# Two-layer hybrid decoder: where the compressed attention branch gets its gate, who squares the attention heads, and the order of the work around them

### Which function is being tuned?

```python
p_cmp = _masked_softmax(sc, cmp_end[None, :] <= t[:, None])
o_cmp = jnp.einsum('bgrqc,bgcd->bgrqd', p_cmp, v_cmp)
...
g = jax.nn.sigmoid(gates.astype(jnp.float32))
out = g[..., 0:1] * unchunk(o_c) + g[..., 1:2] * unchunk(o_s) + g[..., 2:3] * unchunk(o_w)
...
# mixer of one layer
mixed = _head_rmsnorm(jnp.concatenate([conv_out, attn_out], -1), head_norm_g[i])
x = _layer_norm(ALPHA * x + mixed @ w_out[i], ln1_g[i], ln1_b[i])
u = _causal_dwconv(x @ w_up[i], ffn_conv_w[i]) + ffn_conv_b[i]
```

### Which lines change?

The compressed branch becomes og 4 and 5 of `combine`, which multiplies its output in PSUM and adds it; its probabilities get only the mask of visible blocks before the transposes. VectorE squares the heads, and ScalarE's squares go. The squares of the second pair of convolution channels (`mean_squares`, `copy_squares`, roots) come behind the compressed softmax, the splits of units 19 and 20 come before the low parts of the transposed heads, and TensorE's products change places.

```diff
-O_READY = [2, 6, 8, 12]
+O_READY = [2, 6, 8, 12, 13, 14]
...
@@ ScalarE
-                roots_high(L, 1)
                 act.wait_ge(max_done, N_ATT * L + 13)
                 flat = probs[0][:, 0:TT * NH * NBLK]
                 nc.scalar.activation(flat, flat, ACT.Exp, scale=SCALE).then_inc(exp_done, 1)
+                roots_high(L, 1)
                 split_hi(act, L, 20)
                 mix_conv(L, 1)
-                for t in range(TT):
-                    square_heads(L, t)
...
@@ VectorE
             def combine(L, og, chain):
-                br, t = og // 2, og % 2
-
-                dve.wait_ge(exp_done, N_ATT * L + O_READY[og])
+                br, t = (0, 1, 2)[og // 2], og % 2
+
+                if br < 2:
+                    dve.wait_ge(exp_done, N_ATT * L + O_READY[og])
...
-                o = bank[2][:].rearrange("p (h d) -> p h d", h=NH)
+                o = bank[2 if br < 2 else CMP_BANK[t]][:].rearrange("p (h d) -> p h d", h=NH)
...
-            def head_squares(L, t):
-
-                dve.wait_ge(att_sq, 2 * L + t + 1)
-                V.tensor_reduce(mstat[:, t, :], part[:, t, :].rearrange("p (h d) -> p h d", h=NH), AX.X, ALU.add).then_inc(att_ss, 1)
+            def head_squares(L, t, chain):
+
+                chain.wait()
+                chain.mark(V.tensor_tensor(part[:, 1, :], acc[:, t, :], acc[:, t, :], ALU.mult))
+                chain.wait()
+                V.tensor_reduce(mstat[:, t, :], part[:, 1, :].rearrange("p (h d) -> p h d", h=NH), AX.X, ALU.add).then_inc(att_ss, 1)
...
-                copy_squares(L, 1)
                 copy_pT(L, 11)
...
-                roots_low(L, 1)
                 dve.wait_ge(exp_done, N_ATT * L + 13)
...
-                factors_cmp(L, chain)
                 for t in range(TT):
-                    ins = V.tensor_tensor(sc[:, t].rearrange("p (i g) c -> p i g c", g=NG),
-                                          sc[:, t].rearrange("p (i g) c -> p i g c", g=NG),
-                                          coef[:, 2, t].rearrange("p (g i) -> p i g", g=NG).unsqueeze(3)
-                                          .to_broadcast([P, NPAIR, NG, NBLK]), ALU.mult)
+                    ins = V.tensor_tensor(sc[:, t], sc[:, t], bcast(cst[:, C_M01 + NBLK * t:C_M01 + NBLK * (t + 1)], 1,
+                                                                    [P, NH, NBLK]), ALU.mult)
                 ins.then_inc(cmp_p, 1)
+                copy_squares(L, 1)
+                copy_pT(L, 12)
                 combine(L, 3, chain)
-                copy_pT(L, 12)
+                combine(L, 4, chain)
+                roots_low(L, 1)
+                head_squares(L, 0, chain)
                 normalise_conv(L, 1)
-                for t in range(TT):
-                    add_cmp(L, t, chain)
-                head_squares(L, 0)
+                combine(L, 5, chain)
                 mix_conv_low(L, 1)
-                head_squares(L, 1)
-                for t in range(TT):
-                    scale_heads(L, t)
+                head_squares(L, 1, chain)
+                split_lo(V, L, 19)
+                scale_heads(L, 0)
+                scale_heads(L, 1)
+                split_lo(V, L, 20)
                 for t in range(TT):
                     dve.wait_ge(mix_hi, 12 * L + 8 + 4 * t)
                     for j in range(4):
                         tok = slice(P * t, P * (t + 1))
                         mix_low(4 + j, xl[:, 4 + j, tok], xh[:, 4 + j, tok], bank[6 + t][:, P * j:P * (j + 1)])
-                split_lo(V, L, 19)
-                split_lo(V, L, 20)
...
@@ TensorE
-                        mean_squares(L, 1)
                         cmp_scores(L)
...
+                    if n == 11:
+                        out_part(L, 0, 0, 1)
                     times_v(L, n)
 
-                out_part(L, 0, 0, 1)
+                mean_squares(L, 1)
                 transpose_cmp(L)
-                conv_roots(L, 1)
                 times_v_cmp(L, 0)
-                times_v_cmp(L, 1)
                 pe.wait_ge(exp_done, N_ATT * L + 13)
                 out_part(L, 1, 0, 0)
+                times_v_cmp(L, 1)
+                conv_roots(L, 1)
                 out_part(L, 1, 0, 1)
                 out_unit(L, 0, 1)
                 heads_T(L, 0)
```

More of the change, by code:

```diff
@@ L249, in build @@
         pT_done, pT_copied, pv_done, o_read = sem("pT_done"), sem("pT_copied"), sem("pv_done"), sem("o_read")
-        att_summed, att_sq = sem("att_summed"), sem("att_sq")
         att_ss, att_root, att_ready, mixT_done = sem("att_ss"), sem("att_root"), sem("att_ready"), sem("mixT_done")
@@ L491, in mix_conv @@
                     mix_high(j, xh[:, j, :], conv_o[:, j, :])
-            def square_heads(L, t):
-                act.wait_ge(att_summed, 2 * L + t + 1)
-                nc.scalar.activation(part[:, t, :], acc[:, t, :], ACT.Square).then_inc(att_sq, 1)
             def ffn_step(L, s, odd, value, gate, h_user, units, dst=None):
@@ L831, in combine @@
                     V.tensor_tensor(part[:, 0, :].rearrange("p (h d) -> p h d", h=NH), o, c, ALU.mult).then_inc(o_read, 1)
-                    dve.wait_ge(o_read, 4 * L + og + 1)
+                    dve.wait_ge(o_read, 6 * L + og + 1)
                     chain.mark(V.tensor_tensor(acc[:, t, :], acc[:, t, :], part[:, 0, :], ALU.add))
[L835 to L839, removed]
+            def head_squares(L, t, chain):
                 chain.wait()
-                chain.mark(V.reciprocal(c, c))
+                chain.mark(V.tensor_tensor(part[:, 1, :], acc[:, t, :], acc[:, t, :], ALU.mult))
                 chain.wait()
[L843 to L851, removed]
-            def head_squares(L, t):
-                dve.wait_ge(att_sq, 2 * L + t + 1)
-                V.tensor_reduce(mstat[:, t, :], part[:, t, :].rearrange("p (h d) -> p h d", h=NH), AX.X, ALU.add).then_inc(att_ss, 1)
+                V.tensor_reduce(mstat[:, t, :], part[:, 1, :].rearrange("p (h d) -> p h d", h=NH), AX.X, ALU.add).then_inc(att_ss, 1)
             def scale_heads(L, t):
@@ L1197, in times_v @@
                 if n in O_READY:
-                    pe.wait_ge(o_read, 4 * L + O_READY.index(n) + 1)
+                    pe.wait_ge(o_read, 6 * L + O_READY.index(n) + 1)
                 elif n == 0:
@@ L1268, in times_v_cmp @@
                 if t:
-                    pe.wait_ge(o_read, 4 * L + 4)
+                    pe.wait_ge(o_read, 6 * L + 4)
                 pe.matmul(bank[CMP_BANK[t]][:], probsT[0][0:NH * NBLK, P * t:P * (t + 1)], vbd.rearrange("p h d -> p (h d)"),
```

### What did one profiled run look like?

How to read it: one execution, slowest core, us unless ns; L and a number is a source line. 1 busy time by engine, 2 the same in 40 slices (tenths; PEclk the granted TensorE clock), 3 DMA queues, 4 the chain that set the end, 5 groups by cost and what they waited for, 6 DMA issues and landing times.

```text
span 727.6 us, 11890 instructions
## 1 busy us (share of the span) xinstructions
PE 692.0 (95%) x4790; PEld 631.2 (87%) x4790; DVE 491.5 (68%) x696; ACT 342.5 (47%) x483; POOL 151.2 (21%) x54
## 2 busy tenths in 40 slices
PE   4999999896999999999999999999699999999995
PEld 3799899785999999999878999987599999999994
DVE  3655768879676666666696457685968666666646
ACT  4653635514565544544346544453246445555520
POOL 0000020130144444440000000112004444444400
PEclk9999999997999999999999999997989999999999
DMA  9971353144745555555338243430575755555301
GB/s 301 304 234 59 116 175 116 58 154 128 257 158 181 192 199 193 197 198 185 120 118 277 69 135 126 146 117 3 171 259 174 248 187 175 174 173 173 115 0 58
DMA packets 87259, 116.85 MB, mean 161 GB/s; under 512 B 5214, under 2 KB 73520, under 8 KB 87216
## 3 DMA queue, kind: packets, MB, share of 16 engines
q1 hardware_dynamic: 85488, 111.33, 45.9%
q10 hardware_dynamic: 1728, 4.92, 2.1%
HBM read 115.19 MB, written 1.05 MB: 160 GB/s over the span
## 4 chain that ended last, share of the span: by engine, by line
PE 85%; DVE 9%; SPq 2%; DMA 2%; issue 1%; ACT 1%; ACTq 0%; DVEq 0%
PE bank L1122 26%; PE bank L1124 25%; PE bank L1123 25%; PE bank L1204 3%; DVE ring_lo L282 2%; DMA raw<-in_w_in 2%; PE bank L1191 2%; DVE x_tok L911 1%; DVE stats L895 1%; PE bank L1140 1%; DVE x_tok L893 1%; SPq L342 1%; DVE x_tok L919 1%; PE bank L1183 1%; PE bank L1270 1%
## 5 line engine op out<-in xcount | busy, mean ns | idle before, releaser
L1122 PE MATMUL bank<-xh,ring_hi 128*128 128x256 f32 x896 | 257.3, 287 | 1.3 <-DVE xl L724 1.3
L1123 PE MATMUL bank<-xl,ring_hi 128*128 128x256 f32 x896 | 255.1, 285 | 0.0
L1124 PE MATMUL bank<-xh,ring_lo 128*128 128x256 f32 x896 | 254.9, 285 | 0.0
L282 DVE TENSOR_TENSOR ring_lo<-raw,ring_hi 128x2048 fp32r<-128x2048 f32 x103 | 234.5, 2283 | 23.2 <-ACT ring_hi L278 23.1
L278 ACT ACTIVATE ring_hi<-raw 128x2048 fp32r<-128x2048 f32 x103 | 196.0, 1908 | 22.2 <-DMA raw<-in_w_up 12.5
L1122 PEld LDWEIGHTS bank<-xh,ring_hi 128*128 128x128 f32 x896 | 173.5, 194 | 3.0 <-issue 2.0
L1123 PEld LDWEIGHTS bank<-xl,ring_hi 128*128 128x128 f32 x896 | 173.6, 194 | 0.8
L1124 PEld LDWEIGHTS bank<-xh,ring_lo 128*128 128x128 f32 x896 | 173.4, 194 | 0.0
L664 POOL COPY step_par<-ffn_par 128x16 f32 (+1 forms) x22 | 124.7, 5673 | 188.7 <-DVE work L932 188.7
L932 DVE SCALAR_TENSOR_TENSOR work<-bank,step_par,work 128x255 f32<-128x255 f32 (+1 forms) x176 | 72.6, 475 | 110.3 <-ACT work L507 110.3
L507 ACT ACTIVATE work<-bank,step_par 128x256 f32<-128x256 f32 x88 | 44.8, 560 | 137.8 <-PE bank L1124 116.6
(11 more groups left out here) (172 smaller groups left out, 746.4 us busy)
## 6 DMA issues: line engine op xcount, KB each, us to landing
raw<-in_w_up SPq DMA_DIRECT2D x44, 1024.0 KB, 5.1
raw<-in_w_down SPq DMA_DIRECT2D x22, 1024.0 KB, 5.1
raw<-in_w_in SPq DMA_DIRECT2D x21, 1024.0 KB, 5.3
raw<-in_cmp_w SPq DMA_DIRECT2D x8, 1024.0 KB, 5.8
raw<-in_w_out SPq DMA_DIRECT2D x8, 1024.0 KB, 4.8
qkv<-in_ln_g ACTq DMA_DIRECT2D x4, 512.0 KB, 3.6
qkv<-in_ln_b ACTq DMA_DIRECT2D x4, 512.0 KB, 5.2
raw<-in_w_in SPq DMA_DIRECT2D x2, 512.0 KB, 5.1
```

Source lines behind the costliest of these rows:

```text
L282: eng.tensor_tensor(ring_lo[slot_of(L, u)][:], raw[raw_of(L, u)][:], ring_hi[slot_of(L, u)][:].bitcast(fp32), ALU.subtract).then_inc(split ...
L1122: pe.matmul(dst, ah, bh, start=start, stop=False, **kw)
L1123: pe.matmul(dst, ah, bl, start=False, stop=False, **kw)
L1124: return pe.matmul(dst, al, bh, start=False, stop=stop, **kw)
```

### What were the times without the change?

| | before |
|---|---|
| median of three runs | 731.84 us (729.43 to 732.45) |
| the profiled execution: its time, its span | 729.43 us, 727.6 us |
| granted TensorE clock, mean share | 0.977 |
| TensorE matmul busy | 692.0 us (95%) |
| VectorE busy | 491.5 us (68%) |
| ScalarE busy | 342.5 us (47%) |
| GpSimd busy | 151.2 us (21%) |
| chain that ended last | TensorE 85%, VectorE 9% |

### What was predicted before the run?

VectorE's longer chain, which TensorE can't bridge, was taken as the bound: 4.7 us later less 0.4 back, 2 x 4.3 = 8.6 us, plus some 1 us of clock; 731.84 + 9.6 is about 741.5 us, range 737.5 to 746.

### Did it help?

New time over old: 1.014, so slower.

The changed kernel takes 741.52 us (median of four, 738.45 to 744.99), the kernel before 730.63 in the same comparison: 1.014 times as long, interval 1.0105 to 1.0176. Slower by some 10 us. All 36 executions of the changed kernel, over the whole study, have a median of 740.05 us.

A forecast was written before the change was run, and what follows sets the result against it.

The forecast's parts named there:

- Slower, near 741.5 us, because TensorE can't bridge a longer chain on VectorE: Whole kernel: TensorE waits for VectorE's later scaling and low parts, 4.7 us later in a layer; chance 0.91 slower.
- hardly a gap: VectorE between transposes and low parts: 16.5 us of work from 140.5, so low parts start near 157.0 instead of 152.28.
- 4.3: Net delay per layer: low parts 4.7 us later, about 0.4 us back at the residual; two layers 8.6 us.
- All added work has the same price: VectorE's chain charged by busy time: three combinations 5.4 us, squares with sums 2.7, both splits 4.5, within 16.5.
- 0.4 us a layer would come back ahead of the residual: Residual starts as soon as its product ends, with splits done early; TensorE's last products bound it; about 0.4 us back.
- The new gaps would cost about 1 us of clock: Gaps of 1 to 2 us in TensorE may cost clock as well, some 1 us in the mean.
- The other side, splits and third combination hidden in VectorE's waits, 729 us: Splits and third combination fit VectorE's waits; only 0.9 and 0.8 us waits count: 729 us; chances 0.03 faster, 0.06 within 0.5%.

### Why was the prediction right in the total, and where its steps failed?

The main cause: the change puts two splits of weights, 2.28 us each on VectorE, in front of the scaling of the attention heads and of their low parts, while TensorE waits for those; before, they ran behind them, beside TensorE's output products. With only the splits put back the changed kernel took 732.41 us instead of 741.52, by the interval no longer distinguishable from the kernel before (ratio 1.0016, interval 0.9983 to 1.0050); with only the splits moved, the kernel before took 736.62 us instead of 729.54. Among executions with a granted clock of 0.980 the changed kernel took 738.09 to 739.67 us, with the splits put back 731.02 to 732.36, and the kernel before 727.17 to 727.55. So about 7 of 11 us are the splits', and about 4 us the rest of the added work's.

- **Slower, near 741.5 us, because TensorE can't bridge a longer chain on VectorE: right.** TensorE's matmuls were busy 1.9 us more and the span 11.3 us longer. In the two layers TensorE waited 3.2 us for the scaled heads and 3.8 us for their low parts, which stand behind the splits, and 3.2 us for the convolution's low parts, which stand ahead of them. The kernel before had none of these waits.
- **VectorE would run 16.5 us "with hardly a gap" from the transposes to the low parts: the work was right, the gap was not.** In the second layer it took 18.05 us (500.73 to 518.78), of which 1.53 us was idle before the second scaling and 0.34 us behind TensorE. The step that failed is "hardly a gap": it put the wait for the root that GpSimd takes of the sums of squares at nothing. In the kernel before VectorE had waited for that root too:

```profile
151.30 0.69 DVE L861 TENSOR_TENSOR work<-work,mroot 128x512 f32<-128x512 f32 x1 [1.81 <-POOL mroot L649]
```

A split placed ahead of the scalings does not fill this wait. GpSimd's first step on those sums took 2.06 us beside the split and 0.20 us beside a VectorE instruction with one input in PSUM, so the root came only 2.1 us after the split had ended. The stage grew by 5.54 us in that layer (45.77 against 40.23; 4.85 without the 0.34 us behind TensorE and a longer pause of 0.35 us further on), not by 4.3.
- **All added work has the same price: wrong as an account of the cause.** The sum charged two more combinations, the squares and the splits alike. With the splits behind, the gate in the combinations, the squares on VectorE and the late roots together left a stage 1.66 us longer (41.89 against 40.23 in the first layer), and the whole kernel 2.9 us by medians, not clear of noise, or the 4 us at equal granted clock; putting the gate back too gave 731.94 us. Much of that work lies where VectorE waited before, around the compressed products for example.
- **0.4 us a layer would come back ahead of the residual: about right, for the reason given.** From the first products with the attention heads to the transposes of the second tile took 172.35 - 152.78 = 19.57 us before and 538.39 - 519.27 = 19.12 after. The residual, which adds the output product to the token rows, began 1.03 us sooner behind those products (5.74 instead of 6.77), and 0.31 us of it was lost to a wait for TensorE's last products. Another 0.35 us went in the longer pause; with one split between the scalings and the low parts, in a first layer without that pause, it took 174.57 - 155.80 = 18.77 us, so that 0.8 us came back.
- **The new gaps would cost about 1 us of clock: there behind the new wait, not seen in whole executions.** The prediction named no row for it. In the first layer of the profiled execution TensorE ran at 1.2 GHz behind the new 1.90 us wait (512-column products every 0.43 us from 160.2 to 163.6 instead of every 0.23), and from the first head product to the second tile's transposes it took 180.31 - 159.92 = 20.39 us, 1.6 more than the 18.77 above. Of the eight kernels profiled, the four with a split straight ahead of these low parts have this wait in both layers: the clock fell behind it in five of the eight places, and in none of the eight like places of the four kernels without it. The mean granted clock of whole executions was all the same not lower: 0.977 over 36 of the changed kernel, 0.972 over 25 of the kernel before. Every kernel also has stretches at 1.2 GHz elsewhere (the kernel before at 492 to 500 us), and what moves them is not shown.
- **The other side, splits and third combination hidden in VectorE's waits, 729 us: wrong for the splits, partly true for the combination.** With the splits behind, the full combinations moved the median by 0.5 us only, though TensorE's wait for the convolution's low parts was 1.65 us a layer with them and 0.5 without.

So the total was close in part by luck: each layer was put about 1 us too short (4.3 us against 4.85 to 5.54) for want of the wait on GpSimd, and 1 us was charged for a clock loss that whole executions do not show. The two splits also do not cost the same. With one of them in front the median was 732.46 or 734.65 us, with none 732.41, with both 741.52. The first one moved ahead frees the residual, which had started 1.1 us late behind the splits, and so pays about half of its own delay (1.2 to 1.4 us a layer are left); after that VectorE only waits (4.08 us before the second layer's residual), and the second costs 2.11 us of its 2.28.

### What carries over to other kernels?

Work that is not needed yet belongs behind the instruction whose result another engine waits for, even if a gap in front of that instruction looks as long as the work: ask first what ends the gap, and whether the filler holds that up. A program order that looks like spare time for VectorE can be the place where its work ran for nothing beside TensorE; look for where idle time appears after a move (here 4.08 to 5.70 us ahead of the residual), not only for the gap that it fills. Undoing one part of a mixed change tells which part carries it; a price list by busy time alone had spread 10 us over five items, and one of them carried some two thirds. Where the executions' granted clocks differ, compare executions at the same one: by medians the rest of the change cost nothing clear of noise, at equal clock about 4 us.

### What did the runs show of the hardware?

A GpSimd instruction on 128 x 8 values took 0.20 us beside a VectorE multiplication with one input in SBUF and one in PSUM, 0.46 us beside a 0.68 us multiplication and 2.06 us beside a 2.28 us subtraction. These two read two tiles in SBUF, and each time the GpSimd instruction ended with VectorE's. The Trainium skill ("SBUF — State Buffer", Who interferes with whom) describes this as an exclusive lock on a shared pair of ports; the trace agrees, here on a small instruction in the middle of a chain.

Executions of one unchanged program differ by the granted clock: 25 of the kernel before ran from 727.17 us (granted clock 0.980) to 737.35 (0.962). That is about as much as the whole effect of the change, so that medians of few runs near 3 us apart settle little; executions are better compared at equal granted clock, and stages in stretches that ran at full clock.
